# One of three blocks on one core: a head's choice of experts dealt out over other dots, blocks without GpSimd's drain and two semaphore clearings fewer, the slot table made by products

### What does this kernel compute?

```python
def peer_ffn(h, peer_wq, peer_subkeys, peer_u, peer_v):      # 8 heads, 128 keys, 16 of each half, 16 of 256 pairs
    ...
        q = (hb @ peer_wq).reshape(B, Q_BLOCK, PEER_HEADS, 2, PEER_HALF)
        s = jnp.einsum('bqhpd,hpnd->bqhpn', q, peer_subkeys).astype(jnp.float32)
        vals, idx = lax.top_k(s, PEER_TOPK)
        combo = vals[..., 0, :, None] + vals[..., 1, None, :]
        ids = idx[..., 0, :, None] * PEER_KEYS + idx[..., 1, None, :]
        ...
        top_s, pos = lax.top_k(combo, PEER_TOPK)
        expert = jnp.take_along_axis(ids, pos, axis=-1)
        g = jax.nn.softmax(top_s, axis=-1).astype(hb.dtype)
        u_sel = peer_u[expert]
        a = jax.nn.gelu(jnp.einsum('bqhkd,bqd->bqhk', u_sel, hb))
        v_sel = peer_v[expert]
        return jnp.einsum('bqhk,bqhkd->bqd', g * a, v_sel)

def hierarchical_moe(x, wg, bg, we, be, w1, w3, w2):         # 4 groups of 8 experts, 2 experts for each row
    lg = (xt @ wg).astype(jnp.float32) + bg
    gsel = jnp.argmax(lg, axis=-1)
    ...
    top_l, top_i = lax.top_k(le, MOE_TOPK)
    wts = jax.nn.softmax(top_l, axis=-1) * p_top
    eid = gsel[:, None] * MOE_PER_GROUP + top_i
    ...
        hdn = jax.nn.silu(xb @ w1[e]) * (xb @ w3[e])
        return hdn @ w2[e]
```

### What was edited?

Three things change. The steps of a head's choice of experts start at the middle of the head two before it and not at the first dot of the head just before; for that the scores of the next tile are also made and moved one head earlier. Blocks no longer drain GpSimd at their end (shown once; it is the same line in every block), and the clearing of semaphores before the second block and before the third is left out. In the routing, the scatter into a table in memory and its load give way to eight products on TensorE: a 0/1 matrix of tokens by slots times the facts of each token by expert, summed in one bank of PSUM.

```diff
--- before.py
+++ after.py
@@ -87,7 +87,7 @@
 
     with Stage(nc, tag) as st:
         loaded = st.sem("loaded")
-        with nc.Block() as block:
+        with nc.Block(no_gpsimd_drain=True) as block:
             @block.sync
             def _(sp):
                 for dst, src in pairs:
...
@@ -283,7 +283,7 @@
                             product(*step)
                     if h in scores_after:
                         first_scores(scores_after[h])
-                    if h == 5:
+                    if h == 4:
                         later_scores(1)
                 for t in range(1, NT):
                     if t >= 2:
@@ -353,9 +353,9 @@
                     diagonals(g - 1, PT - 2, PT)
                     if g <= PH and g - 1 in scores_after:
                         first_scores(scores_after[g - 1])
-                    if g == 6:
+                    if g == 5:
                         scores(1)
-                    if h == 6 and 1 <= t < NT - 1:
+                    if h == 5 and 1 <= t < NT - 1:
                         scores(t + 1)
 
             @block.vector
@@ -482,16 +482,19 @@
                 finish(keys(0))
                 for g in range(G):
                     t, h = divmod(g, PH)
-                    coming = keys(g + 1) if g + 1 < G else iter(())
+                    if g == 0:
+                        coming = keys(1)
                     for i in range(PT):
                         dot(g * PT + i)
                         if g and i == 0:
                             weigh(g - 1)
+                        if i == PT // 2:
+                            finish(coming)
+                            coming = keys(g + 2) if g + 2 < G else iter(())
                         for _ in range(3):
                             next(coming, None)
                         if i == PT - 4:
                             softmax(g)
-                    finish(coming)
                     if h == 2 and t:
                         collect(t - 1)
                     if t == NT - 1 and 3 <= h < 3 + NT - 1:
...
@@ -2562,7 +2565,6 @@
     raw, xg, ob, banks, wts, over, rows_in, rows_out, w_slot = (f[n] for n in ("raw", "xg", "ob", "banks", "wts", "over", "rows_in",
                                                                               "rows_out", "w_slot"))
     xT = [b[:, 0:2, :].rearrange("p r n -> p (r n)").rearrange("p (k l) -> p k l", k=KD) for b in (f["high"], f["low"])]
-    table = nc.dram_tensor("slot_table", (P * NE, 4), F32, kind="Internal").ap()
     squares, lgT = st.sb("squares", [P, D]), f["act_h"]
     w_raw, w_high, w_low = st.sb("w_raw", [P, KD, NL]), st.sb("rw_high", [P, KD, NL], F32R), st.sb("rw_low", [P, KD, NL], F32R)
     sums, means, roots = (st.sb(n, [P, NT]) for n in ("sums", "means", "roots"))
@@ -2572,11 +2574,10 @@
     same, hot, part = st.sb("same", [P, NT, NE]), st.sb("hot", [P, 2, NT, NE]), st.sb("part", [P, 2, NT, NE])
     hits, before, pos, count = (st.sb(n, s) for n, s in (("hits", [P, NT, NE]), ("before", [P, NT, NE]), ("pos", [P, NT, NE]),
                                                          ("count", [P, NE])))
-    at, at_u, most = st.sb("at", [P, 2, NT]), st.sb("at_u", [P, 2, NT], U32), st.sb("most", [P, 1])
-    facts, empty, slots = st.sb("facts", [P, 2, NT, 4]), st.sb("empty", [P, NE, 4]), st.sb("slots", [P, NE, 4])
-    (rows_loaded, router_loaded, empty_set, table_empty, last_loaded, x_stored, slot_written, slots_in) = (
-        st.sem(n) for n in ("rows_loaded", "router_loaded", "empty_set", "table_empty", "last_loaded", "x_stored",
-                            "slot_written", "slots_in"))
+    at, most, facts = st.sb("at", [P, 2, NT]), st.sb("most", [P, 1]), st.sb("facts", [P, 2, NT, 4])
+    filled, at_slot = (b.rearrange("p (c n) -> p c n", c=2 * NT) for b in (ob[:, 0, :], squares[:, :]))
+    rows_loaded, router_loaded, last_loaded, x_stored, slots_made = (
+        st.sem(n) for n in ("rows_loaded", "router_loaded", "last_loaded", "x_stored", "slots_made"))
     meaned, mean_ready, varied, rooted, x_ready, turned, x_high, x_low = (
         st.sem(n) for n in ("r_meaned", "r_mean_ready", "r_varied", "r_rooted", "r_x_ready", "r_turned", "r_x_high", "r_x_low"))
     eps_set, w_rounded, w_rest, routed, copied, lg_turned, cleared = (
@@ -2595,11 +2596,7 @@
         chain = Chain(dve, ln_chain)
         yield -50.0
         nc.vector.memset(eps[:, :], LN_EPS).then_inc(eps_set, 1)
-        chain.step(nc.vector.memset(empty[:, :, :], 0.0))
-        chain.step(nc.vector.memset(facts[:, :, :, :], 0.0))
-        chain.join()
-        nc.vector.memset(empty[:, :, 0], float(L)).then_inc(empty_set, 1)
-        nc.vector.memset(empty[:, :, 1], 2.0 * L).then_inc(empty_set, 1)
+        chain(nc.vector.memset(facts[:, :, :, 3], 1.0))
         order = (("mean", 0), ("mean", 1), ("norm", 0), ("mean", 2), ("norm", 1), ("mean", 3), ("norm", 2), ("low", 0), ("low", 1),
                  ("norm", 3), ("low", 2), ("low", 3), ("low", 4), ("low", 5), ("low", 6), ("low", 7))
         for i, (what, t) in enumerate(order):
@@ -2685,9 +2682,14 @@
             tr = nc.tensor.transpose(banks[1][:, NL * t:NL * t + NL], lgT[0:NL, tile(t)], C["ident"][0:NL, 0:NL])
         tr.then_inc(lg_turned, 1)
         pe.wait_ge(hits_ready, 1)
+        nc.tensor.matmul(banks[3][:, 0:P], C["ones"], C["all_cum"], start=True, stop=True)
         flat = hits[:, :, :].rearrange("p t e -> p (t e)")
         nc.tensor.matmul(banks[2][:, 0:NT * NE], C["all_cum"], flat, start=True, stop=True)
         nc.tensor.matmul(banks[2][:, NT * NE:2 * NT * NE], C["ones"], flat, start=True, stop=True).then_inc(cum_done, 1)
+        pe.wait_ge(at_ready, 1)
+        for c in range(2 * NT):
+            mm = nc.tensor.matmul(banks[4][:, 0:4 * NE], at_slot[:, c, :], filled[:, c, :], start=(c == 0), stop=(c == 2 * NT - 1))
+        mm.then_inc(slots_made, 1)
 
     def router_vector(dve):
         chain = Chain(dve, chain_sem)
@@ -2740,6 +2742,11 @@
         chain(nc.vector.tensor_tensor(m8[:, :, 1], m8[:, :, 0], e1[:, :], ALU.mult))
         for a in range(2):
             chain.step(nc.vector.tensor_copy(facts[:, a, :, 2], m8[:, :, a]))
+        chain.join()
+        chain(nc.vector.tensor_tensor(filled.rearrange("p c (f e) -> p c f e", f=4),
+                                      hot[:, :, :, :].rearrange("p a t e -> p (a t) e").unsqueeze(2).broadcast_to([P, 2 * NT, 4, NE]),
+                                      facts[:, :, :, :].rearrange("p a t f -> p (a t) f").unsqueeze(3)
+                                      .broadcast_to([P, 2 * NT, 4, NE]), ALU.mult))
         dve.wait_ge(cum_done, 1)
         within = banks[2][:, 0:NT * NE].rearrange("p (t e) -> p t e", t=NT)
         in_tile = banks[2][:, NT * NE:2 * NT * NE].rearrange("p (t e) -> p t e", t=NT)
@@ -2751,9 +2758,9 @@
         chain(nc.vector.tensor_tensor(part[:, :, :, :], hot[:, :, :, :], pos[:, :, :].unsqueeze(1).broadcast_to([P, 2, NT, NE]),
                                       ALU.mult))
         chain(nc.vector.reduce_sum(at[:, :, :], part[:, :, :, :], AX))
-        chain(nc.vector.tensor_scalar(at[:, :, :], at[:, :, :], -1.0, float(NE), ALU.add, ALU.mult))
-        chain(nc.vector.tensor_tensor(at[:, :, :], at[:, :, :], f8[:, :, 0:2].rearrange("p t a -> p a t"), ALU.add))
-        nc.vector.tensor_copy(at_u[:, :, :], at[:, :, :]).then_inc(at_ready, 1)
+        nc.vector.tensor_tensor(at_slot, banks[3][:, 0:P].unsqueeze(1).broadcast_to([P, 2 * NT, P]),
+                                at[:, :, :].rearrange("p a t -> p (a t)").unsqueeze(2).broadcast_to([P, 2 * NT, P]),
+                                ALU.is_equal).then_inc(at_ready, 1)
         chain(nc.vector.tensor_tensor(count[:, :], before[:, NT - 1, :], in_tile[:, NT - 1, :], ALU.add))
         chain(nc.vector.reduce_max(most[:, :], count[:, :], AX))
         chain.step(nc.vector.tensor_scalar(over[:, 0:1], most[:, :], float(P), None, ALU.is_gt))
@@ -2763,21 +2770,24 @@
         chain(nc.vector.tensor_tensor(wts[:, :, :], part[:, 0], part[:, 1], ALU.add))
         chain(nc.vector.tensor_scalar(pos[:, :, :], pos[:, :, :], float(P), None, ALU.is_gt))
         chain(nc.vector.tensor_tensor(wts[:, :, :], wts[:, :, :], pos[:, :, :], ALU.mult))
-        dve.wait_ge(slots_in, 16)
-        chain.step(nc.vector.tensor_copy(rows_in[:, :], slots[:, :, 0]))
-        chain.step(nc.vector.tensor_copy(rows_out[:, :], slots[:, :, 1]))
-        chain.step(nc.vector.tensor_copy(w_slot[:, :], slots[:, :, 2]))
+        dve.wait_ge(slots_made, 1)
+        of_slot = banks[4][:, 0:4 * NE].rearrange("p (f e) -> p f e", f=4)
+        chain(nc.vector.tensor_scalar(before[:, 0, :], of_slot[:, 3, :], -1.0, -8.0 * L, ALU.add, ALU.mult))
+        for a in range(2):
+            chain.step(nc.vector.tensor_tensor(before[:, a + 1, :], of_slot[:, a, :], before[:, 0, :], ALU.add))
+        chain.step(nc.vector.tensor_copy(w_slot[:, :], of_slot[:, 2, :]))
         chain.join()
-
-    with nc.Block() as block:
```

(16 more changed lines are left out.)

### What did one profiled run look like?

How to read it: one execution, slowest core, us unless ns; L and a number is a source line. 1 busy time by engine, 2 the same in 40 slices (tenths; PEclk the granted TensorE clock), 3 DMA queues, 4 the chain that set the end, 5 groups by cost and what they waited for, 6 DMA issues and landing times. The chain is left out here.

```text
span 3791.9 us, 35221 instructions
## 1 busy us (share of the span) xinstructions
PE 3178.0 (84%) x11734; PEld 1986.2 (52%) x11734; DVE 2415.6 (64%) x4630; ACT 1402.8 (37%) x2228; POOL 1176.3 (31%) x1103
## 2 busy tenths in 40 slices
PE   8988789877777777777688988997699999598878
PEld 4655533332232232222266876875588888465556
DVE  4866447666766776677477446445698898644444
ACT  2324212222222222222143323333488888534443
POOL 0000047777777777777500000000122222000000
PEclk9988799999999999999998988898799999799898
DMA  8322069999999999999831210134699999521101
GB/s 274 108 84 78 27 238 396 395 376 400 403 407 403 407 404 408 406 396 400 339 111 54 78 39 12 51 89 172 242 363 376 374 369 371 187 56 45 34 28 56
DMA packets 421239, 896.39 MB, mean 236 GB/s; under 512 B 38081, under 2 KB 179137, under 8 KB 420418
## 3 DMA queue, kind: packets, MB, share of 16 engines
q0 software_dynamic: 157984, 549.57, 36.9%
q1 hardware_dynamic: 263074, 344.54, 26.7%
HBM read 891.80 MB, written 27.35 MB: 242 GB/s over the span
## 5 line engine op out<-in xcount | busy, mean ns | idle before, releaser
L268 PE MATMUL peer_acc<-peer_vbuf,peer_diag 128*128 128x512 f32 x2016 | 980.2, 612 | 294.1 <-DMA peer_vbuf<-in_peer_v,peer_experts 210.6
L441 DVE CUSTOM_DVE_ANT_0 peer_junk<-peer_ubuf,firsts_h 128x1024 f32<-128x1024 f32 x512 | 626.5, 1225 | 385.6 <-DMA peer_ubuf<-in_peer_u,peer_experts 347.6
L268 PEld LDWEIGHTS peer_acc<-peer_vbuf,peer_diag 128*128 128x128 f32 x2016 | 350.9, 190 | 912.5 <-issue 461.0
L208 POOL DMA_INDIRECT peer_ubuf<-in_peer_u,peer_experts x512 | 524.1, 1024 | 674.1 <-DVE peer_experts L412 513.9
L219 POOL DMA_INDIRECT peer_vbuf<-in_peer_v,peer_experts x512 | 519.7, 1015 | 156.1 <-issue 111.6
L326 ACT ACTIVATE peer_diag<-all_consts,peer_weights 128x128 f32<-128x128 f32 x504 | 192.0, 398 | 801.8 <-PE peer_acc L268 733.0
L3030 DVE TENSOR_TENSOR slotted_low<-slotted_raw,slotted_high 128x2048 fp32r<-128x2048 f32 x192 | 434.0, 2288 | 66.0 <-ACT slotted_high L2979 66.0
L2979 ACT ACTIVATE slotted_high<-slotted_raw 128x2048 fp32r<-128x2048 f32 x192 | 365.5, 1920 | 70.6 <-PE slotted_h L2936 51.0
L2797 POOL MEMSET slotted_xg<- 128x4096 f32 x1 | 3.5, 3512 | 750.9 <-POOLq L60 750.9
L2936 PE MATMUL slotted_h<-slotted_high,slotted_xT_high 128*128 128x512 f32 x512 | 205.0, 400 | 6.2 <-DVE slotted_low L3030 4.1
L2936 PE MATMUL slotted_h<-slotted_high,slotted_xT_low 128*128 128x512 f32 x512 | 201.6, 394 | 0.0
(11 more groups left out here) (747 smaller groups left out, 5800.0 us busy)
## 6 DMA issues: line engine op xcount, KB each, us to landing
slotted_raw<-in_moe_w SPq DMA_DIRECT2D x192, 1024.0 KB, 8.2
mixers_raw<-in_w_in SPq DMA_DIRECT2D x56, 512.0 KB, 3.7
firsts_ada_raw<-in_w_ada SPq DMA_DIRECT2D x64, 256.0 KB, 2.7
third_raw<-in_w_in SPq DMA_DIRECT2D x30, 512.0 KB, 3.6
firsts_raw<-in_w_in SPq DMA_DIRECT2D x28, 512.0 KB, 4.1
firsts_ada_first<-in_w_ada SPq DMA_DIRECT2D x8, 1024.0 KB, 13.4
ffn_w_raw<-in_peer_wq SPq DMA_DIRECT2D x16, 512.0 KB, 6.2
peer_ubuf<-in_peer_u,peer_experts POOLq DMA_INDIRECT x512, 6.6
```

The source lines that it names most:

```text
L208: pool.indirect_dma_start(ubuf[:, n % R, :], None, A["peer_u"], bass.IndirectOffsetOnAxis(ap=experts[:, t, m:m + 1], axis=0))\
L268: mm = nc.tensor.matmul(acc[t % 2][j][:, :], diag[:, q % 4, :], vbuf[:, n % R, j * BANK:(j + 1) * BANK], start=(m == 0), stop=(m == E - 1 ...
L441: nc.vector.tensor_tensor_reduce(junk[:, n % 2, :], ubuf[:, n % R, :], h2[:, t, :], 1.0, 0.0, ALU.mult, ALU.add, act_in[:, t, m:m + 1]).th ...
```

### How fast was the old version?

| | us |
|---|---|
| median of three runs | 3789.59 (3784.01 to 3794.03) |
| profiled execution | 3793.87 |
| its span | 3791.9 |
| PE busy | 3178.0 (84%) |
| DVE busy | 2415.6 (64%) |
| ACT busy | 1402.8 (37%) |
| POOL busy | 1176.3 (31%) |
| peer_ubuf gathers (512), POOL busy | 524.1 |
| peer_vbuf gathers (512), POOL busy | 519.7 |

### What was predicted before the run?

The prediction took the row gathers to set the pace of the expert retrieval. It summed 3789.6 + 20 lost at late scores - 16 saved elsewhere = 3793.6 us, and predicted 3793 us, range 3774 to 3807.

### Faster or slower?

The kernel now needs 2.5% more time.

The change made the kernel slower: 3884.43 us (median of eight runs, 3876.06 to 3895.02) against 3790.02 (eight runs, 3784.01 to 3798.53); the ratio is 1.0249, 95% interval 1.0233 to 1.0266. The profiled execution took 3891.33 us, its span is 3889.5 us, 97.6 more than before.

What follows compares the result with a forecast made beforehand.

Steps and rivals of the forecast that it cites:

- Having a head's choice earlier gives nothing there.: Expert retrieval: row gathers set the pace and GpSimd waits for chosen experts only once, so earlier choices gain nothing.
- Two stands at the late scores of heads 6 and 7, about 20 us: Retrieval: VectorE stands about 24 us twice, GpSimd 8 to 12 of each; about 20 us lost together.
- 16 us saved elsewhere: Outside the retrieval: 9 us at two block boundaries, perhaps 1 for drains, 6 in the routing.
- The forecast of 6 us there: Routing: multiplications, eight products and moves replace VectorE's 12.02 us wait for the slot table, saving 6 us.
- The other side: Retrieval: tensor engine and ring cover heads 6 and 7's late scores, leaving savings, 3774 us; faster by over 0.3%: 0.27.

### Why was the prediction wrong?

The forecast was no change, 3793 us with a range of 3774 to 3807; measured were 3884. The main cause of the slowdown is that the steps of the choice of experts now meet the softmax after the thirteenth dot of every head. The dot behind them starts late, gathers of GpSimd then begin early in a running dot and are held until that dot is over, and GpSimd's gathers, which pace the retrieval, grow. With the softmax alone moved to a dot without steps the changed kernel took 3805.4 us instead of 3884.4: 79 us of the loss. The second cause, 30 us, is that VectorE, and GpSimd behind it, twice stands still for scores that TensorE makes no earlier than before. With the steps dealt as before and the rest of the change kept, the retrieval's loss of 105 us is gone and the kernel took 3779.7 us.

**"Having a head's choice earlier gives nothing there."** Right as far as it went: GpSimd waited once for chosen experts before and once after. It was the step that failed all the same, because it took the move of the steps as free wherever no one waits for them. VectorE's steps have a price by their place: before the change softmax and steps lay in different halves of a head, and the dot behind the softmax started 2.74 us after the one before it, close to the mean of 2.60 over all dots (900 to 1700 us). The forecast never asked what else VectorE does after the thirteenth dot, where the softmax lies. In the trace after the change that dot's successor starts 3.31 us later. The price of the meeting, which the forecast put at nothing, was 79 us.

**How a late dot costs GpSimd time.** The traces before and after show one regularity: a gather that begins while a dot runs ends about 0.81 us after the dot's end; one that begins outside a dot takes 0.94 us on average. Between 900 and 1700 us about half of the gathers began inside a dot in both kernels, but they took 1.054 us on average before and 1.280 after. GpSimd's time in all 1024 gathers went from 1043.8 to 1138.0 us. Moving the softmax away from the steps brought it to 1063.9 us; with the steps in their old places, where the softmax had been apart from them, bringing the two together raised it from 1049.2 to 1098.2 us and cost 48.5 us. A dot reads two tensors in SBUF, the memory on the chip that the engines work in, and a gather reads its list of rows there. The Trainium skill, "SBUF — State Buffer", section "Who interferes with whom", says that a VectorE instruction with two inputs in SBUF contends with a GpSimd instruction that reads SBUF and that the second of the two to issue blocks fully; the traces agree where the dot came first, by the 0.81 us just named. Of the reverse they show little: a dot that began 0.05 us or more after a gather took at most 1.23 us, its usual time, and only dots that began within 0.04 us of a gather's start took longer, up to 1.30 us. Which port is held no run here shows.

**Two stands at the late scores of heads 6 and 7, about 20 us.** The mechanism was right and the term small. After the change VectorE stood for 23.24 and 33.05 us before the choices of heads 6 and 7 (forecast: 24 each), and GpSimd for 11.04 and 13.99 us behind it (forecast: 8 to 12 each). Starting these two choices half a head later, on top of the moved softmax, took the time from 3805.4 to 3775.8 us. So 30 us hung on them, where GpSimd's waiting was 25 us; a difference of 5 lies within the spread of these runs (3795 to 3828 and 3772 to 3802 us).

**16 us saved elsewhere.** Right in kind, and the size lies within what was measured. With the retrieval as before and the rest of the change kept the kernel took 3779.7 us against 3790.5, 10.8 less (ratio 0.9950 to 0.9991, which is 3 to 19 us). In the profile after the change the boundary before the mixers fell from 5.10 to 0.95 us, the one before the third block from 14.2 to 7.9, and VectorE's wait for the slot table from 12.02 to 2.20, of which the new operations take back part: from the matrix of hits to the first list of rows 7.2 us were saved. The forecast of 6 us there does not follow from its own prices: two multiplications at 1.3 us, eight products at 0.64 and 1 us of moves make 8.7 and leave 3.3 of the 12.02. It came close to the 7.2 because the products ran beside other work of VectorE and left a wait of 2.20 us, where the forecast had charged 5.1 for them. Clearing, drains and slot table were not run one by one.

**The other side.** The forecast named only a faster way out, that the late scores would be covered. A slower one was not looked for beyond the two stands.

Two things stay open. One is why the same meeting costs 48.5 us with the steps in their old places and 79 in the new ones. The longer interval after the meeting there (3.31 us against 2.96) fits, but no run isolates it. The other is how one late dot lengthens gathers through a whole head: only 17 of the 94 us lie right behind that dot. The runs show that the sum hangs on the meeting, not the way from dot to dot.

### What carries over to other kernels?

When steps of side work are dealt out between the operations that keep an engine in pace with transfers, list for each slot everything that the engine does there before moving them: here one slot with both softmax and steps, in each head, cost 79 us. An engine whose idle time costs nothing can still set the pace of another by when its instructions run. And when a loop is started earlier, check each of its inputs, the one-off ones at the start of the sequence too: only heads 6 and 7 of 32 had late scores, and they cost 30 us.

### What did the runs show of the hardware that was not expected?

A gather of 128 rows takes GpSimd 0.94 us on average when it begins outside a dot of VectorE, and up to 2.00 us when it begins just after the dot's start. It ends about 0.81 us after the dot, almost wherever in the dot it starts: of 295 such gathers after the change, the middle eight tenths ended 0.80 to 0.83 us after. The exceptions begin in the first 0.05 us of a dot, where most took 0.94 us, or in its last 0.13 us, where 0.94 us reach past the 0.81. A VectorE step with one input was not seen to hold a gather: 373 in the six traces of this case began inside a maximum (MAX8), and none of them took over 0.943 us. A gather that begins shortly before a dot is not lengthened, though the dot then runs beside it (0.94 us at 1197.65 in the trace after, 0.22 us ahead of a dot). So in the retrieval, where both kernels run the same dots and the same 1024 gathers and about half of the gathers begin inside a dot, GpSimd's time differs by 94 us with the place in the dot at which they begin.
